# Fetching w_ada in two halves of eight pieces, the rotary angles at the front, the other fetches chained behind

### What is the reference?

```
shift, scale, gate = split(silu(c) @ w_ada + b_ada)           # w_ada: 1024 x 3072
h    = rms_norm(x, norm_pre) * (1 + scale) + shift
xa, ga, q, k, v, gb = split(h @ w_in)                          # w_in: 1024 x 3072
xa   = causal_depthwise_conv(xa)                               # width 4
ya   = rms_norm(rg_lru(xa) * silu(ga), norm_rec)               # gates: block-diagonal products, then a scan over time
q, k = rotary(q, positions), rotary(k, positions)
yb   = rms_norm(dilated_attention(q, k, v) * silu(gb), norm_att)
out  = x + gate * rms_norm(concat(ya, yb) @ w_out, norm_post)
```

### Which lines change?

The fetch of w_ada's first 2048 columns, eight pieces of 128 x 2048, becomes sixteen of 128 x 1024: first all eight of the shift half, then all eight of the scale half. VectorE sums them in that order, and TensorE makes the eight columns of each half when its sum is done. VectorE works out the angles of the rotation before the sums; ScalarE takes both sines before the squares of x. The projection of slot 0 waits for hT in parts. The order of fetches: q's weights after piece 14, v's after q's have landed; wbd, x of chunk 1 and then the mask, and the w_lru pieces of slot 1, after v's have landed; the w_lru pieces of slots 2 and 3 after x of chunk 1 has landed. No computation is added or removed.

```diff
@@ -317,26 +317,30 @@
         def _(sp):
             sp.dma_start(out=pp, in_=pp_d).then_inc(sem("ld_pp"), 16)
 
-            def ld_ada(kc):
-                sp.dma_start(out=wada_sl[kc], in_=wada_d[kc * 128:(kc + 1) * 128, 0:2 * D]).then_inc(sem("ld_wada%d" % kc), 16)
+
+            def ld_ada(h, kc):
+                sp.dma_start(out=wada_sl[kc][:, h * D:(h + 1) * D], in_=wada_d[kc * 128:(kc + 1) * 128, h * D:(h + 1) * D]).then_inc(sem("ld_wada%d" % (8 * h + kc)), 16)
 
             def ld_x(blk):
                 if blk >= 4:
                     sp.wait_ge(sem("v_xn"), blk - 3)
                 sp.dma_start(out=xs[blk % 4], in_=x_d[blk * 128:(blk + 1) * 128, :]).then_inc(sem("ld_x%d" % (blk % 4)), 16)
 
-            ld_ada(0)
             sp.dma_start(out=posi, in_=pos_d).then_inc(sem("ld_pos"), 16)
-            ld_x(0)
-            sp.dma_start(out=mask32, in_=mask_d).then_inc(sem("ld_mask"), 16)
-            for t in range(1, 4):
-                ld_ada(t)
+            for t in range(4):
+                ld_ada(0, t)
                 ld_x(t)
             for t in range(4, 8):
-                ld_ada(t)
+                ld_ada(0, t)
+            for t in range(8):
+                ld_ada(1, t)
+
+            sp.wait_ge(sem("ld_wv"), 16)
             sp.dma_start(out=wbd.rearrange("p g m -> p (g m)"), in_=wbd_d).then_inc(sem("ld_wbd"), 16)
             for t in range(4, NB):
                 ld_x(t)
+                if t == 7:
+                    sp.dma_start(out=mask32, in_=mask_d).then_inc(sem("ld_mask"), 16)
 
             sp.wait_ge(sem("v_xn"), NB)
             for kc in range(8):
@@ -393,19 +397,25 @@
             pool.memset(onesb, 1.0).then_inc(c, 1)
             pool.memset(ones64, 1.0).then_inc(c, 1)
 
-            pool.wait_ge(sem("ld_wada4"), 16)
+            pool.wait_ge(sem("ld_wada12"), 16)
             load_x(0, 0)
             load_x(1, 0)
-            pool.wait_ge(sem("ld_wada6"), 16)
+            pool.wait_ge(sem("ld_wada14"), 16)
+            load_w("q")
+
+            pool.wait_ge(sem("v_acc"), 16)
+            for cj in range(4):
+                pool.memset(XA[cj][:, 0:4], 0.0).then_inc(sem("p_xa0"), 1)
+            pool.wait_ge(sem("ld_wq"), 16)
             load_w("v")
-            load_w("q")
-            for cj in range(1, 4):
+            pool.wait_ge(sem("ld_wv"), 16)
+            load_x(0, 1)
+            load_x(1, 1)
+
+            pool.wait_ge(sem("ld_x3"), 32)
+            for cj in range(2, 4):
                 load_x(0, cj)
                 load_x(1, cj)
-
-            pool.wait_ge(sem("v_acc"), 8)
-            for cj in range(4):
-                pool.memset(XA[cj][:, 0:4], 0.0).then_inc(sem("p_xa0"), 1)
 
 
             def tail(s):
@@ -471,11 +481,11 @@
                 ins.then_inc(sem("t_xT"), 1)
 
 
-            def ada_columns():
-                pe.wait_ge(sem("v_acc"), 8)
+            def ada_columns(h):
+                pe.wait_ge(sem("v_acc"), 8 * h + 8)
                 pe.wait_ge(sem("p_const"), 3)
-                for i in range(16):
-                    ins = pe.matmul(bank(5, i, i + 1), lhsT=acc[:, i * 128:(i + 1) * 128], rhs=ones32[:, 0:1], start=True, stop=True)
+                for i in range(8):
+                    ins = pe.matmul(bank(4 + h, i, i + 1), lhsT=acc[:, h * D + i * 128:h * D + (i + 1) * 128], rhs=ones32[:, 0:1], start=True, stop=True)
                 ins.then_inc(sem("t_modc"), 1)
 
             def modulated(tc):
@@ -486,10 +496,13 @@
                 tc, cj = s // 4, s % 4
                 if s < 4:
                     pe.wait_ge(sem("ld_p%s%d" % ("xg"[g], cj)), 16)
-                if cj == 0:
+                if cj == 0 and s > 0:
                     modulated(tc)
                 o = turn(PROJI[s, g])
                 for kc in range(8):
+                    if s == 0 and g == 0 and kc % 2 == 0:
+
+                        pe.wait_ge(sem("v_hT" if kc % 4 else "a_hT"), 2 * (kc // 4) + 2)
                     ins = pe.matmul(o, lhsT=WX[g][:, cj, kc, :], rhs=hT[:, kc, tc * 512:(tc + 1) * 512], start=(kc == 0), stop=(kc == 7))
                 ins.then_inc(sem("t_ga" if g else "t_xa"), 1)
 
@@ -522,6 +535,8 @@
             def gates(s):
                 cj = s % 4
                 pe.wait_ge(sem("v_conv"), 4 * s + 4)
+                if s == 0:
+                    pe.wait_ge(sem("ld_wbd"), 16)
                 for g in range(2):
                     if s == NS - 1:
 
@@ -555,8 +570,8 @@
             pe.wait_ge(sem("v_const"), 1)
             for p in range(4):
                 x_transpose(0, p)
-            ada_columns()
-            pe.wait_ge(sem("ld_wbd"), 16)
+            ada_columns(0)
+            ada_columns(1)
             for s in range(NS):
                 if s >= 1:
                     gates(s - 1)
@@ -699,15 +714,15 @@
                         act.activation(out=hT[:, kc, tc * 512:(tc + 1) * 512], in_=bank16(tr_bank(("x", tc, p)))[:, kk * 512:(kk + 1) * 512],
                                        func=AF.Identity, scale=smc(SM_G1 + kc), bias=smc(SM_SHIFT + kc)).then_inc(sem("a_hT"), 1)
 
-            x_square(0, range(4))
-            x_rstd(0)
             act.wait_ge(sem("v_ang"), 9)
             act.activation(out=SN, in_=ANG, func=AF.Sin).then_inc(sem("a_sin"), 1)
-            act.wait_ge(sem("v_g1"), 3)
-            hT_even(0, (0, 2))
             act.wait_ge(sem("v_ang"), 14)
             act.wait_ge(sem("v_trig"), 2)
             act.activation(out=SN, in_=ANG, func=AF.Sin).then_inc(sem("a_sin"), 1)
+            x_square(0, range(4))
+            x_rstd(0)
+            act.wait_ge(sem("v_g1"), 3)
+            hT_even(0, (0, 2))
 
 
             def evac_xa(s):
@@ -916,8 +931,6 @@
         def _(dve):
             dve.wait_ge(sem("p_const"), 5)
             dve.tensor_copy(out=ident, in_=ident32).then_inc(sem("v_const"), 1)
-            dve.wait_ge(sem("ld_mask"), 16)
-            dve.tensor_copy(out=maskT, in_=mask32).then_inc(sem("v_const"), 1)
             dve.wait_ge(sem("a_sp"), 2)
             for c0, f in ((SM_C4, 4.0), (SM_N4, -4.0), (SM_N8, -8.0)):
                 dve.tensor_scalar(out=smc(c0, 4), in0=smc(SM_SP, 4), scalar1=f, scalar2=None, op0=ALU.mult).then_inc(sem("v_c8"), 1)
@@ -928,14 +941,16 @@
                 for b in range(4):
                     dve.tensor_scalar(out=xn[b], in0=xs[b], scalar1=smc(SM_RSTD + 4 * tc + b), scalar2=None, op0=ALU.mult).then_inc(sem("v_xn"), 1)
 
-            def ada_sum(kc):
-                dve.wait_ge(sem("ld_wada%d" % kc), 16)
+            def ada_sum(h, kc):
+                a = acc[:, h * D:(h + 1) * D]
+                w = wada_sl[kc][:, h * D:(h + 1) * D]
+                dve.wait_ge(sem("ld_wada%d" % (8 * h + kc)), 16)
                 if kc == 0:
                     dve.wait_ge(sem("a_sc"), 1)
-                    dve.tensor_scalar(out=acc, in0=wada_sl[0], scalar1=smc(SM_SC), scalar2=None, op0=ALU.mult).then_inc(sem("v_acc"), 1)
+                    dve.tensor_scalar(out=a, in0=w, scalar1=smc(SM_SC), scalar2=None, op0=ALU.mult).then_inc(sem("v_acc"), 1)
                 else:
-                    dve.wait_ge(sem("v_acc"), kc)
-                    dve.scalar_tensor_tensor(out=acc, in0=wada_sl[kc], scalar=smc(SM_SC + kc), in1=acc, op0=ALU.mult, op1=ALU.add).then_inc(sem("v_acc"), 1)
+                    dve.wait_ge(sem("v_acc"), 8 * h + kc)
+                    dve.scalar_tensor_tensor(out=a, in0=w, scalar=smc(SM_SC + kc), in1=a, op0=ALU.mult, op1=ALU.add).then_inc(sem("v_acc"), 1)
 
             def hT_odd(tc, ps_):
                 for p in ps_:
@@ -945,12 +960,6 @@
                         dve.tensor_scalar(out=hT[:, kc, tc * 512:(tc + 1) * 512], in0=bank16(tr_bank(("x", tc, p)))[:, kk * 512:(kk + 1) * 512],
                                           scalar1=smc(SM_G1 + kc), scalar2=smc(SM_SHIFT + kc), op0=ALU.mult, op1=ALU.add).then_inc(sem("v_hT"), 1)
 
-            for kc in range(3):
-                ada_sum(kc)
-            ada_sum(3)
-            x_norm(0)
-            for kc in range(4, 8):
-                ada_sum(kc)
 
             ang = sem("v_ang")
             C1 = 6.28125
@@ -981,21 +990,31 @@
                 dve.tensor_tensor(out=ANG, in0=ANG, in1=KF, op=ALU.add).then_inc(ang, 1)
 
             wrap(5)
-            dve.wait_ge(sem("t_modc"), 1)
-            dve.tensor_tensor(out=smc(SM_SHIFT, 8), in0=bank(5, 0, 8), in1=ppc(PP_BSH, 8), op=ALU.add).then_inc(sem("v_g1"), 1)
-            dve.scalar_tensor_tensor(out=smc(SM_G1, 8), in0=bank(5, 8, 16), scalar=1.0, in1=ppc(PP_BSC, 8), op0=ALU.add, op1=ALU.add).then_inc(sem("v_g1"), 1)
-            dve.wait_ge(sem("v_g1"), 2)
-            dve.tensor_tensor(out=smc(SM_G1, 8), in0=smc(SM_G1, 8), in1=ppc(PP_NPRE, 8), op=ALU.mult).then_inc(sem("v_g1"), 1)
-            dve.wait_ge(sem("v_g1"), 3)
-            hT_odd(0, (1, 3))
+            ada_sum(0, 0)
+            ada_sum(0, 1)
             dve.wait_ge(sem("a_sin"), 1)
```

(21 more changed lines are left out.)

### Where does the old version spend its time?

How to read it: one execution, slowest core, us unless ns; L and a number is a source line. 1 busy time by engine, 2 the same in 40 slices (tenths; PEclk the granted TensorE clock), 3 DMA queues, 4 the chain that set the end, 5 groups by cost and what they waited for, 6 DMA issues and landing times.

```text
span 531.5 us, 11607 instructions; the slowest of 8 cores (529.1 to 531.5 us)
## 1 busy us (share of the span) xinstructions
PE 401.8 (76%) x4213; PEld 218.6 (41%) x4244; DVE 348.6 (66%) x491; ACT 351.2 (66%) x510; POOL 98.2 (18%) x92
## 2 busy tenths in 40 slices
PE   0025879788597968789898733699999999299993
PEld 0025344333243423334343212477777777034441
DVE  1477667477669788998987454578877786224432
ACT  3202399889788976788778877588888887133331
POOL 1040000000000100000000000223543345136675
PEclk9999999989889998999998775699999999699998
DMA  8999960330201660231600080640000001219986
GB/s 236 341 296 217 203 166 20 71 89 1 80 1 42 125 111 2 80 79 36 165 1 1 0 292 25 86 78 2 4 2 4 5 2 35 88 42 288 295 295 229
DMA packets 15640, 54.95 MB, mean 103 GB/s; under 512 B 1632, under 2 KB 3808, under 8 KB 13920
## 3 DMA queue, kind: packets, MB, share of 16 engines
q1 hardware_dynamic: 12816, 45.81, 27.5%
q0 software_dynamic: 2768, 8.39, 9.9%
HBM read 52.10 MB, written 10.49 MB: 118 GB/s over the span
## 4 chain that ended last, share of the span: by engine, by line
PE 42%; ACT 18%; DVE 16%; DMA 10%; issue 10%; SPq 1%; DVEq 1%; POOLq 0%; POOL 0%; ACTq 0%
PE ps L630 11%; DMA big<-x 10%; PE ps L665 10%; PE ps L600 7%; PE ps L512 5%; PE ps L493 4%; DVE big L1033 3%; ACT L747 2%; PE ps L507 2%; DVE big L1063 2%; ACT big L857 2%; DVE big L1065 2%; ACT big L747 2%; DVE big L1029 2%; ACT big L685 2%
## 5 line engine op out<-in xcount | busy, mean ns | idle before, releaser
L512 PE MATMUL ps<-big 128*128 128x512 bf16 x381 | 90.9, 389 | 9.4 <-DVE big L1065 9.2
L857 ACT ACTIVATE big<-ps 128x1024 bf16<-128x1024 f32 x76 | 75.5, 1018 | 12.2 <-PE ps L600 11.5
L1127 DVE TENSOR_TENSOR big<-big 128x1024 bf16<-128x1024 bf16 x76 | 66.5, 899 | 25.4 <-ACT big L857 24.5
L630 PE MATMUL ps<-big 128*64 128x32 bf16 (+2 forms) x1784 | 71.9, 241 | 3.0 <-ACT big L777 1.8
L493 PE MATMUL ps<-big 128*128 128x512 bf16 x242 | 62.0, 409 | 12.3 <-DVE big L1065 5.4
L600 PE MATMUL ps<-big 64*128 64x32 bf16 (+1 forms) x984 | 51.3, 251 | 17.4 <-ACT big L798 9.1
L665 PE MATMUL ps<-big 128*128 128x512 bf16 x251 | 57.2, 385 | 6.1 <-DVE big L1148 4.5
L512 PEld LDWEIGHTS ps<-big 128*128 128x128 bf16 x384 | 37.1, 99 | 54.6 <-issue 16.1
L630 PEld LDWEIGHTS ps<-big 128*64 128x64 bf16 x1784 | 51.9, 122 | 15.2 <-issue 11.5
L600 PEld LDWEIGHTS ps<-big 64*128 64x128 bf16 x984 | 35.1, 136 | 33.8 <-issue 33.1
L414 POOL COPY big<-big 128x3 f32<-128x3 f32 x16 | 3.4, 211 | 246.5 <-DVE big L1011 246.5
(11 more groups left out here) (112 smaller groups left out, 629.1 us busy)
## 6 DMA issues: line engine op xcount, KB each, us to landing
big<-x SPq DMA_DIRECT2D x32, 512.0 KB, 6.9
big<-w_ada SPq DMA_DIRECT2D x8, 1024.0 KB, 19.8
out<-big SPq DMA_DIRECT2D x16, 512.0 KB, 4.7
big<-w_att POOLq DMA_DIRECT2D x4, 1024.0 KB, 14.4
big<-w_ada SPq DMA_DIRECT2D x8, 512.0 KB, 4.3
big<-vscr SPq DMA_DIRECT2D x2, 2048.0 KB, 10.1
big<-w_lru POOLq DMA_DIRECT2D x8, 256.0 KB, 28.1
vscr<-big SPq DMA_DIRECT2D x1, 2048.0 KB, 13.4
```

The costliest lines, as they stand in the source:

```text
L512: ins = pe.matmul(o, lhsT=hT[:, kc, i * 128:(i + 1) * 128], rhs=W_[:, kc, :], start=(kc == 0), stop=(kc == 7))
L630: ins = pe.matmul(of, lhsT=lh, rhs=rh, start=fresh[what, a], stop=False, skip_group_check=True)
L857: act.activation(out=Pt[pt], in_=view(ps[:, sb_ * 512:sb_ * 512 + 1], [[512, 2], [1, 512]]), func=AF.Exp, scale=0.125).then_inc(sem("a_e"), 1)
L1127: dve.tensor_tensor(out=pv, in0=pv, in1=mview, op=ALU.mult).then_inc(sem("v_p"), 1)
```

### How long did it take before?

| | |
|---|---|
| time, median of 3 runs | 533.35 us (532.75 to 534.59) |
| profiled execution: its time, its span | 532.99 us, 531.5 us |
| TensorE busy | 401.8 us (76%) |
| VectorE busy | 348.6 us (66%) |
| ScalarE busy | 351.2 us (66%) |
| DMA queue issued by SyncE (q1) | 45.81 MB, 27.5% of 16 engines |
| DMA queue issued by GpSimd (q0) | 8.39 MB, 9.9% of 16 engines |

### What happened to the run time?

New time over old: 1.0161, so slower.

The changed kernel takes 540.92 us (median of 4 runs, 540.21 to 547.02) against 533.23 us (532.75 to 534.59) for the kernel before on the same chip. The ratio is 1.0161, with a 95% interval of 1.0109 to 1.0212: slower by 7.7 us.

The account below looks back on a forecast made before the run. The front was taken as bound by fetches: 61 us of DMA work plus a 3 us start land x of chunk 1 near 64 us, its squares end about 66 us, and later slots gain about 3 us: 533.35 becomes 530.3 us, range 526.0 to 534.0.

Parts of the forecast that it names:

- The start of slot 0: Front, TensorE's first slot: it should start near 47 us, 8 us earlier than 54.99 us.
- That most of this is not passed on: Front to later slots: of slot 0's 8 us, slots from 1 on move forward by only about 3 us.
- the landing of x of chunk 1: Front fetches: x issued near 54 us, after v's weights, lands near 64 us; its last squares end at about 66 us.
- DMA work (42 us and 19 us): Fetches up to the end of x of chunk 1: some 42 us and 19 us on two queues, 61 us, plus start and gaps.
- The other side: Front: v's weights nearer 14.4 us, x issued near 60, landed near 71 us, time 536 us; slower by over 0.3%: 0.13.
- the chain then does not pass through slot 0: Front, kernel before: the chain waits instead for chunk 1's x blocks, landed at 65.8 us, and their squares.

### Why was the prediction wrong?

The prediction was 530.3 us, 3 us faster than before; the time is 540.9 us, 7.7 us slower.

**The main cause.** The change makes three fetches wait for one another: q's weights, then v's, then wbd and the x blocks of chunk 1. The kernel before with nothing but this chain added took 540.8 us, where it takes 532.8 to 534.1 us without it; the changed kernel took 540.9 and, run again, 540.0 us. Cores with a mean granted clock of 0.89 or more ("at full clock") take 4.8 us longer in the mean with the chain alone (535.3 against 530.5) and 5.0 us with the whole change (535.3 against 530.3). On core 2 of the changed kernel the chain runs 36.81 us (q issued), 47.9 (landed), 48.46 (v issued), 58.3 (landed), 58.75 (first x issued), 73.2 us (last x landed). Before, the last x landed at 65.8 us with its issue at 28.5 to 30.5 us, amid the others. So the chain by itself is enough for the whole loss. It is not the only thing in the change that costs: with both waits gone the rest still costs the mean core 1.7 us (532.2 against 530.5), and 4.6 us with v's weights ahead of q's (534.9 against 530.3). These losses do not add up to the 5.0 us of the whole change.

**The start of slot 0: right.** It was forecast at 47 us, 8 us earlier; it came at 46.8 to 49.0 us on the eight cores (before: 54.0 to 55.4), because the last sum over w_ada ended 2 us earlier (40.9 us on core 2, before 43.1), 8 columns (3.55 us) stand behind it instead of 16 (6.96 us), no sine stands before hT, and the first matmul waits for only a part of hT.

**That most of this is not passed on: right, and too weak.** All of it is lost, with the chain and without it. With both waits taken out of the changed kernel (v's weights for q's, x for v's), slot 0 started at 48.62 us on core 2 and TensorE then stood 7.08 us before v's weights, until 62.71 us; the 6 cores at full clock spanned 532.2 us, not less than the 530.5 before. With v's weights ahead of q's besides, it stood 8.03 us before q's, until 61.90 us, and the runs at full clock took 537.8 to 539.7 us. On core 2 the DMA engines stayed busy until 60 us in both (a share of 0.93 and more), so the weights came no earlier for TensorE's being ready.

**A term that the prediction left out: the clock behind such a wait.** In these two kernels TensorE started early and then stood, and from 60 to 66 us, when the fills came, its granted clock was 0.50 to 0.72 on the eight cores, against 0.96 to 1.00 before (0.50 and 1.00 are its levels of 1.2 and 2.4 GHz). ScalarE takes the squares of chunk 1 only behind the eviction of the first v block. With both waits out this came at 66.38 us on core 2 instead of 64.52, and the normalisation of chunk 1 1.9 us later (73.10 against 71.25); x had landed before, at 62.3 us. The 8 matmuls of the block take 1.8 us longer at the lower clock, nearly all of the 1.9. With v's weights ahead of q's the eviction came at 67.39 us: 1.1 us by the later start of the fills, 1.8 us by the clock. A kernel with TensorE kept busy through the wait was not tried.

**The step that failed: the landing of x of chunk 1, "issued near 54 us and lands near 64 us".** It was summed as DMA work (42 us and 19 us) plus a start of 3 us; gaps where one fetch waits for another were named, but 42, 19 and 3 are 64 already, so they stood at nothing. They were not nothing: from 48 to 60 us on core 2 the share of the DMA engines was 0.49, where it had been 1.00 before, while v's weights were alone in flight. The terms on core 2, one by one: q's weights landed at 47.9 us, not 45; v's landed 9.8 us after an issue 0.5 us later, not after the 8.4 us that was the shortest landing before; from the first issue of x to its last landing it took 14.5 us, not 10. Together 9 us: 73.2 us instead of 64. On the eight cores v's weights took 8.0 to 10.4 us and the last x landed at 69.4 to 75.7 us. The Trainium skill (DMA: Bandwidth & Descriptors, "Anatomy of one DMA — SWDGE (gpsimd) path") gives a GpSimd fetch a fixed part of about 2 us beside its bytes, mostly until the last byte is confirmed. The trace agrees that a lone fetch leaves the engines idle for a part, but the part is larger: v's weights, 2.1 MB read, took 8.0 to 10.4 us from issue to landing. By that page's fit, counting the bytes read, it would be an estimated 6.8 us. The page's bandwidth figures are for one core at work; here all eight were.

**The other side was named and priced too low.** The prediction's strongest opposite case was v's weights taking nearer to 14.4 us, x issued near 60 us and landed near 71 us, for 536 us. Its outcome came about, though not by its condition: v's weights took 9.8 us, and x was issued at 58.75 us on core 2 because q's had landed late too, and landed at 73.2 us on core 2 and 75.7 us on core 1. The price missed that the time is that of the slowest core: normalisation of chunk 1 started within 1.8 us on all cores before (69.7 to 71.5 us) and within 6.3 us after (72.6 to 78.9 us). On core 1, the last in this, it came 8.3 us later than before and the span grew by 8.5 us.

**Undoing one wait is not enough.** With x freed and q's and v's weights still one after the other, x landed by 56 us, but v's weights at 65 us on core 2, and normalisation of chunk 1 still started at 72.6 to 76.3 us, because ScalarE does the squares behind the eviction of the first v block. The two conditions of the squares were close together already before the change: on core 2 the first v block was evicted from 64.52 us on, and the last x landed at 65.8 us. So the prediction's reading that "the chain then does not pass through slot 0" held by about 1 us only. With v's weights sent right behind q's and x still waiting, the pair landed at 54.1 instead of 58.3 us and the kernel took 536.8 to 537.6 us. So of the 6.5 to 7.7 us the serial pair alone accounts for 3 to 4, comparing runs of different rounds.

**What stays open.** With both waits gone, of q's and v's weights, issued from 36.5 us on, the second was there only at 62.1 us on core 2, where it was there at 59.4 us before (issued from 36.0 us on). Whether that comes from w_ada in smaller pieces or from x standing further ahead in SyncE's queue was not tried. The halves of w_ada and the angles at the front were never run without each other, so their shares in the loss are not known.

### What carries over to other kernels?

Order of need is not a reason to wait for a landing: while a stage is limited by fetches, issue in the order of need but keep at least two fetches in flight, since with a single one the engines' share was 0.49 here, against 1.00 before. Before pulling an engine's start forward, ask what it needs next; 8 us of earlier matmuls became 5 to 8 us of waiting for weights on core 2, and where the wait was 7 to 8 us the matmuls behind it ran at about half the clock. With several cores, price a longer serial chain by the slowest core, not by the mean.

### What did the runs show of the hardware?

Two neighbouring cores do not get their fetches at the same pace once the front is a serial chain. With the chain alone, normalisation of chunk 1 started on cores 0 and 1 at 76.54 and 71.56 us, on 2 and 3 at 71.35 and 76.27, on 4 and 5 at 71.14 and 75.68, on 6 and 7 at 74.06 and 77.13; before, the two of a pair differed by 0.2 to 1.8 us, and with both waits gone by 0.1 to 1.1 us. The Trainium skill (HBM Reference, "Specifications (TRN2)") says that two cores share a stack's bandwidth. That fits the pairs; no run here shows why one of the two comes off worse.

The records also show a granted clock of 0.81 of full, between the two levels of 0.5 and 1.0 (1.2 and 2.4 GHz). In the changed kernel with x not waiting for v's weights, cores 2, 3, 6 and 7 were granted 0.81 from 80 to 100 us, and cores 0, 1, 4 and 5 were granted 1.00. The same matmuls took 436 ns there and 379 ns here; core 2, then core 0:

```profile
L524 PE MATMUL ps<-big 128*128 128x512 bf16 x47 | 13.0, 436 | 0.0
```

```profile
L524 PE MATMUL ps<-big 128*128 128x512 bf16 x60 | 13.8, 379 | 0.1
```

The Trainium skill (TensorE: Matmul & The Clock Gate, "Seeing it yourself") tells of a current limiter at 13/16 of the clock, which is this level, and has it act on a whole die of four cores. Here two cores of each die were at that level while the other two were at 1.00; whether it is this limiter, no run here shows.
